# Two expert layers with their borders by token block, the next projection's first group in float32, and shorter chains ahead of the experts

**Trace summary.** How to read it: one execution, slowest core, us unless ns; L and a number is a source line. 1 busy time by engine, 2 the same in 40 slices (tenths; PEclk the granted TensorE clock), 3 DMA queues, 4 the chain that set the end, 5 groups by cost and what they waited for, 6 DMA issues and landing times.

```text
span 2306.9 us, 27205 instructions
## 1 busy us (share of the span) xinstructions
PE 2151.0 (93%) x10961; PEld 1436.2 (62%) x10961; DVE 1040.3 (45%) x1515; ACT 760.7 (33%) x1078; POOL 79.2 (3%) x104
## 2 busy tenths in 40 slices
PE   7889999998697999999869999989999999998999
PEld 6554333333385433333338888878888888877887
DVE  4920000001473000000147677757677676865775
ACT  4531111110263111111033335644434334554432
POOL 2000000000000000000010002000000000200000
PEclk9989999999997999999989999999999999999999
DMA  7279999999947999999976555235565555414551
GB/s 279 110 298 428 428 427 426 428 428 427 344 154 304 429 427 428 428 427 428 428 279 196 182 177 175 83 110 171 178 197 163 186 183 163 148 50 155 192 188 67
DMA packets 167224, 618.29 MB, mean 268 GB/s; under 512 B 7528, under 2 KB 116240, under 8 KB 142544
## 3 DMA queue, kind: packets, MB, share of 16 engines
q1 hardware_dynamic: 164656, 612.00, 69.0%
q0 software_dynamic: 2464, 4.84, 0.8%
HBM read 615.76 MB, written 1.05 MB: 267 GB/s over the span
## 4 chain that ended last, share of the span: by engine, by line
PE 74%; DMA 16%; DVE 6%; ACT 2%; DVEq 1%; issue 1%; ACTq 0%
PE W L2109 18%; DMA moe_own<-in_moe_w 16%; PE W L2295 13%; PE W L2296 6%; PE acc L1977 4%; PE acc L1978 4%; PE acc L1981 4%; PE W L1949 4%; PE W L1950 3%; PE W L1951 3%; PE W L2093 2%; PE W L2299 2%; PE acc L2102 2%; DVE w_lo L1191 1%; PE W L2298 1%
## 5 line engine op out<-in xcount | busy, mean ns | idle before, releaser
L1191 DVE TENSOR_TENSOR w_lo<-raw,w_hi 128x2048 fp32r<-128x2048 f32 (+2 forms) x206 | 451.7, 2197 | 205.8 <-ACT w_hi L735 196.5
L735 ACT ACTIVATE w_hi<-raw 128x2048 fp32r<-128x2048 f32 (+2 forms) x206 | 377.7, 1835 | 352.3 <-PE acc L1981 169.8
L2295 PE MATMUL W<-xT_both,w_hi 128*128 128x512 f32 x1232 | 441.7, 397 | 2.1 <-DVE xT_both L1217 2.1
L1495 DVE TENSOR_TENSOR hid<-W,hid 128x512 f32<-128x512 f32 x32 | 22.1, 692 | 739.7 <-PE W L2109 739.7
L2296 PE MATMUL W<-xT_both,w_lo 128*128 128x256 f32 x1232 | 345.2, 280 | 0.0
L2295 PEld LDWEIGHTS W<-xT_both,w_hi 128*128 128x128 f32 x1232 | 231.5, 188 | 52.7 <-issue 2.7
L2296 PEld LDWEIGHTS W<-xT_both,w_lo 128*128 128x128 f32 x1232 | 232.5, 189 | 7.8
L2109 PE MATMUL W<-moe_split,xe 128*64 128x512 f32 x672 | 152.3, 600 | 17.3 <-DMA moe_split<-in_moe_w 14.0
L1949 PE MATMUL W<-w_hi,xT_both 128*128 128x474 f32 (+1 forms) x400 | 155.4, 388 | 6.6 <-DVE w_lo L1191 4.8
L1950 PE MATMUL W<-w_lo,xT_both 128*128 128x474 f32 (+1 forms) x400 | 153.6, 384 | 0.0
L1951 PE MATMUL W<-w_hi,xT_both 128*128 128x474 f32 (+1 forms) x400 | 153.2, 383 | 0.0
(11 more groups left out here) (383 smaller groups left out, 2897.3 us busy)
## 6 DMA issues: line engine op xcount, KB each, us to landing
moe_own<-in_moe_w SPq DMA_DIRECT2D x60, 2048.0 KB, 31.9
moe_split<-in_moe_w SPq DMA_DIRECT2D x60, 2048.0 KB, 30.0
moe_raw<-in_moe_w SPq DMA_DIRECT2D x54, 2048.0 KB, 31.0
raw<-in_ffn_w_gate SPq DMA_DIRECT2D x44, 1024.0 KB, 5.3
raw<-in_ffn_w_up SPq DMA_DIRECT2D x44, 1024.0 KB, 5.3
raw<-in_ffn_w_down SPq DMA_DIRECT2D x44, 1024.0 KB, 5.0
moe_xt<-in_moe_w SPq DMA_DIRECT2D x18, 2048.0 KB, 33.3
raw<-in_w_in SPq DMA_DIRECT2D x32, 948.0 KB, 4.9
```

The costliest lines, as they stand in the source:

```text
L735: s.activation(w_hi[split_slot(c)][:, 0:cols], raw[slot_of(c)][:, 0:cols], ACT.Copy).then_inc(hi_ready, 1)
L1191: v.tensor_tensor(w_lo[split_slot(c)][:, 0:cols], raw[slot_of(c)][:, 0:cols], w_hi[split_slot(c)][:, 0:cols].bitcast(F32), ALU.subtract).t ...
L2295: t.matmul(wide, hi[:, cols], xT_both[:, kc].rearrange("p h t -> p (h t)"), start=(kc == 0), stop=False)
```

**Starting point.**

| what | value |
|---|---|
| median of 3 runs | 2311.47 us (2310.72 to 2311.89) |
| profiled execution, its own time | 2308.73 us |
| span of the profiled execution | 2306.9 us |
| TensorE matmul busy | 2151.0 us (93%) |
| VectorE busy | 1040.3 us (45%) |
| ScalarE busy | 760.7 us (33%) |
| HBM over the whole span | 615.76 MB read, 267 GB/s mean |
| DMA share and rate from 150 to 600 us | 0.99, 419 GB/s |
| DMA share and rate from 760 to 1200 us | 0.99, 414 GB/s |
| granted TensorE clock from 600 to 640 us | 0.87 |
| chain of work that ended last | PE 74%, DMA 16%, DVE 6%, ACT 2% |

**Reference program.**

```python
def first_block(x, ...):
    for layer in range(DEPTH):                      # DEPTH = 2
        if layer % 2 == 0:
            m = conv_mixer(x, ...)                  # 31-tap depthwise convolution, layer norm, silu, projections
        else:
            m = rglru_mixer(x, ...)                 # projection, 4-tap convolution, gates, linear recurrence
        x = layer_norm(ALPHA * x + m, ln1_g[layer], ln1_b[layer])
        f = moe(x, w_router, b_router, moe_w1[layer], moe_w3[layer], moe_w2[layer])
        x = layer_norm(ALPHA * x + f, ln2_g[layer], ln2_b[layer])
    return x

def route(...):                                     # the end of it; 4 groups of 4 experts
    probs = jax.nn.softmax(logits, axis=-1)
    pg = probs.reshape(t, N_EXPERT_GROUPS, EXPERTS_PER_GROUP)
    group_score = lax.top_k(pg, TOP_K)[0].sum(-1)
    g_sel = jnp.argmax(group_score, axis=-1)
    p_in = jnp.take_along_axis(pg, g_sel[:, None, None], axis=1)[:, 0]
    top_p, top_i = lax.top_k(p_in, TOP_K)
    gates = top_p / jnp.sum(top_p, axis=-1, keepdims=True)

def expert_block(args):
    xb, e = args
    hb = jax.nn.silu(xb @ w1[e]) * (xb @ w3[e])
    return hb @ w2[e]
```

**Patch.** Behind each expert layer the norm is computed for one token block after the other: the last expert's scatter signals when its first block is done, and VectorE's passes (subtract, scale, multiply by the gain, add the bias) are merged into two per block; GpSimd and ScalarE take no more part in applying it. The odd projection's first group of columns is computed in float32 straight from the raw slots and an unsplit transpose of x (`whole_xT`); the split of x follows for the other groups. Ahead of the experts: five more of the 31 convolution taps go to TensorE and ScalarE, the router's sums are spread over the taps, a weight split moves behind the silu, the router's softmax loses its division and several small passes, the first expert's chunk waits for half of its tokens, the third raw slot of the ring is fetched behind the two own slots, and in the odd mixer the second decay stands ahead of a copy and a split while the last halves come in two parts. The diff, without the lines that only renumber semaphores and without unchanged lines:

```diff
@@
-CONV_A_PE = 25
+CONV_A_PE = 30
+SUMS_FROM = 10
@@
-def projection(c0, w, groups, n, first=0, after_moe=None, order=range(KC)):
+def projection(c0, w, groups, n, first=0, after_moe=None, order=range(KC), whole=0):
...
+            if RAW_SLOTS <= i < RAW_SLOTS + whole:
+                sp.wait_ge(used, (c0 + (i - RAW_SLOTS + 1)).v)
@@
         fetch(second)
-    sp.wait_ge(lo_ready, last_split(third))
-    fetch(third)
     sp.wait_ge(*region_free)
...
         fetch(m)
+    sp.wait_ge(lo_ready, last_split(third))
+    fetch(third)
     sp.wait_ge(used, c_end)
@@
-projection(N(C_ODD_IN), A["odd_w_in"][0], 2 * D // 512, 512, 3, order=ODD_GROUPS)
+projection(N(C_ODD_IN), A["odd_w_in"][0], 2 * D // 512, 512, 3, order=ODD_GROUPS, whole=2)
...
-moe(1, C_ODD_OUT + OUT_CHUNKS, (od["gates"], 8), (od["done"], 2))
+moe(1, C_ODD_OUT + OUT_CHUNKS, (od["gates"], 8), (od["done"], 3))
@@
-    act.wait_ge(ln_mv, i + 1)
+    act.wait_ge(ln_mv, 3 * layer + 1)
...
-    act.wait_ge(ln_rs, i + 1)
+    act.wait_ge(ln_rs, layer + 1)
...
-def layer_norm(i, c_next=None):
-    if c_next is not None:
-        split(N(c_next), after_moe=i // 2)
-    act.wait_ge(ln_mv, i + 1)
-    s.activation(std[:], mv[:, :, 1], ACT.Sqrt, bias=lneps[:]).then_inc(ln_std, 1)
-    act.wait_ge(ln_rs, i + 1)
-    s.activation(x[:, 1, :], x[:, 1, :], ACT.Identity, bias=nmr[:, 1:2], scale=rstd[:, 1:2]).then_inc(ln_x1a, 1)
-    if c_next is not None:
-        for k in range(1, AHEAD - 1 if c_next == C_LAYERS else AHEAD):
-            split(N(c_next + k), after_moe=i // 2)
+def block_root(layer, b):
+    act.wait_ge(ln_mv, 3 * layer + b + 2)
+    s.activation(std[:, b:b + 1], mv[:, b, 1:2], ACT.Sqrt, bias=lneps[:]).then_inc(ln_std, 1)
@@
-    if i == 0:
-        split(N(C_EVEN_OUT + AHEAD))
@@
+split(N(C_EVEN_OUT + AHEAD))
@@
-    s.activation(prob[:], prob[:], ACT.Exp).then_inc(rt["exp"], 1)
+    for b in range(TB):
+        last = s.activation(prob[:, b, :], prob[:, b, :], ACT.Exp, bias=rmax[:, b:b + 1])
+    last.then_inc(rt["exp"], 1)
@@
+def whole_copies(b):
+
+    for h in range(2):
+        act.wait_ge(xt_ps, turned_already(N(2)) + 2 * b + h + 1)
+        s.activation(whole_xT[:, 4 * h:4 * h + 4, b * P:(b + 1) * P],
+                     acc[:, 2 * b + h, :].rearrange("p (k t) -> p k t", k=4), ACT.Copy).then_inc(ln_copied, 1)
+
 experts(0)
-layer_norm(1, C_ODD_IN)
-transposed(N(2))
+act.sem_inc(hi_ready, 1)
+act.sem_inc(hi_ready, 1)
+block_root(0, 0)
+whole_copies(0)
+split(N(C_ODD_IN + 2))
+block_root(0, 1)
+whole_copies(1)
+act.drain()
+for q in range(4):
+    s.activation(xT_hi[:, 2 * q:2 * q + 2, :], whole_xT[:, 2 * q:2 * q + 2, :], ACT.Copy).then_inc(xt_hi_s, 1)
 act.wait_ge(od["pad"], 1)
@@
 split(c + 9)
+decay(1)
 columns(3)
 split(c + 10)
-decay(1)
 gain(1)
@@
-layer_norm(3, C_LAYERS)
+split(N(C_LAYERS))
+block_root(1, 0)
+split(N(C_LAYERS + 1))
...
-def rms(call, at0, gain):
+def rms(call, at0, gain, between=None):
...
-    s.activation(xn[:, 0, own], x[:, 0, own], ACT.Square, scale=D ** -0.5, accum_out=squares[:, 0:1])
+    s.activation(sg[:].rearrange("p f t -> p (f t)"), x[:, 0, own], ACT.Square, scale=D ** -0.5, accum_out=squares[:, 0:1])
...
+    if between is not None:
+        between()
...
-    s.activation(xn[:, 1, own], x[:, 1, own], ACT.Square, scale=D ** -0.5, accum_out=squares[:, 2:3])
+    s.activation(sg[:].rearrange("p f t -> p (f t)"), x[:, 1, own], ACT.Square, scale=D ** -0.5, accum_out=squares[:, 2:3])
@@
-    rms(N(0, (l, 3)), N(0, (l, 2)), gain_of("ffn1_norm_2", l))
+    rms(N(0, (l, 3)), N(0, (l, 2)), gain_of("ffn1_norm_2", l), (lambda: block_root(1, 1)) if l == 0 else None)
@@
-def layer_norm(i, ready, count):
-    dve.wait_ge(ready, count)
-    for b in range(TB):
-        v.scalar_tensor_tensor(x[:, b, :], x[:, b, :], ALPHA, acc[:, 2 * b:2 * b + 2, :].rearrange("p a n -> p (a n)"),
-                               ALU.mult, ALU.add)
-    v.drain()
-    for b in range(TB):
-        for n in range(2):
-            v.bn_stats(stats[:, b, n, :], x[:, b, 512 * n:512 * (n + 1)])
-    v.drain()
-    for b in range(TB):
-        v.bn_aggr(mv[:, b, :], stats[:, b, :, :].rearrange("p a s -> p (a s)"))
+    v.drain()
+def norm_block(layer, b, done):
+    dve.wait_ge(*((me["sc"], NE * (layer + 1)) if b else (ln_acc0, 2 * layer + 2)))
+    v.scalar_tensor_tensor(x[:, b, :], x[:, b, :], ALPHA, acc[:, 2 * b:2 * b + 2, :].rearrange("p a n -> p (a n)"),
+                           ALU.mult, ALU.add)
+    v.drain()
+    for n in range(2):
+        v.bn_stats(stats[:, b, n, :], x[:, b, 512 * n:512 * (n + 1)])
+    v.drain()
+    v.bn_aggr(mv[:, b, :], stats[:, b, :, :].rearrange("p a s -> p (a s)"))
...
-    dve.wait_ge(ln_std, i + 1)
-    v.reciprocal(rstd[:], std[:])
-    v.drain()
-    v.scalar_tensor_tensor(nmr[:], mv[:, :, 0], -1.0, rstd[:], ALU.mult, ALU.mult)
-    v.drain().then_inc(ln_rs, 1)
-    v.tensor_scalar(x[:, 0, :], x[:, 0, :], mv[:, 0, 0:1], rstd[:, 0:1], ALU.subtract, ALU.mult)
-    v.drain()
-    dve.wait_ge(ln_in, 32 * (i + 1))
-    v.tensor_tensor(x[:, 0, :], x[:, 0, :], lng[:], ALU.mult)
-    v.drain()
-    v.tensor_tensor(x[:, 0, :], x[:, 0, :], lnb[:], ALU.add)
-    v.drain().then_inc(ln_x0, 1)
-    dve.wait_ge(ln_x1a, i // 2 + 1)
-    v.tensor_tensor(x[:, 1, 512:], x[:, 1, 512:], lng[:, 512:], ALU.mult)
-    v.drain()
-    v.tensor_tensor(x[:, 1, 512:], x[:, 1, 512:], lnb[:, 512:], ALU.add)
-    v.drain()
-    dve.wait_ge(ln_x1, i // 2 + 1)
-    if i == 3:
-        dve.sem_inc(rm["x0"], 1)
-        dve.sem_inc(rm["x1a"], 1)
-    dve.sem_inc(x_ready, 1)
+    if b == 0:
+        dve.wait_ge(ln_in, 64 * (layer + 1))
+    v.scalar_tensor_tensor(x[:, b, :], x[:, b, :], mv[:, b, 0:1], lng[:], ALU.subtract, ALU.mult)
+    dve.wait_ge(ln_std, 3 * layer + b + 2)
+    v.reciprocal(rstd[:, b:b + 1], std[:, b:b + 1])
+    v.drain()
+    v.scalar_tensor_tensor(x[:, b, :], x[:, b, :], rstd[:, b:b + 1], lnb[:], ALU.mult, ALU.add)
+    v.drain().then_inc(done, 1)
@@
 last.then_inc(ev["an"], 1)
-rest(N(C_EVEN_OUT + AHEAD))
 dve.wait_ge(ev["silu"], 1)
 v.tensor_tensor(xT_lo[:, 0:4, :], a2[:], xT_hi[:, 0:4, :].bitcast(F32), ALU.subtract).then_inc(ev["done"], 1)
+rest(N(C_EVEN_OUT + AHEAD))
 layer_norm_router(0, C_EVEN_OUT + OUT_CHUNKS)
-def top_ranks(values, greater, equal, out, n, groups):
+def top_ranks(values, both, out, n, groups):
...
     other, own = values.unsqueeze(2).to_broadcast(shape), values.unsqueeze(3).to_broadcast(shape)
+    greater, equal = both[:, :, :, 0:n], both[:, :, :, n:2 * n]
+    v.tensor_tensor(equal, other, own, ALU.is_equal)
     v.tensor_tensor(greater, other, own, ALU.is_gt)
-    v.tensor_tensor(equal, other, own, ALU.is_equal)
     v.drain()
...
     v.drain()
-    v.tensor_tensor(greater, greater, equal, ALU.add)
-    v.drain()
-    v.tensor_reduce(out, greater, AX, ALU.add)
+    v.tensor_reduce(out, both, AX, ALU.add)
     v.drain()
@@
-    v.tensor_tensor(prob[:], acc[:, 0, 0:TB * NE].rearrange("p (b e) -> p b e", b=TB), rstd[:].unsqueeze(2).to_broadcast(wide), ALU.mult)
-    v.drain()
-    v.tensor_tensor(prob[:], prob[:], router_fix[:], ALU.add)
-    v.drain()
-    v.tensor_reduce(rmax[:], prob[:], AX, ALU.max)
-    v.drain()
-    v.tensor_tensor(prob[:], prob[:], rmax[:].unsqueeze(2).to_broadcast(wide), ALU.subtract)
+    for b in range(TB):
+        v.scalar_tensor_tensor(prob[:, b, :], acc[:, 0, NE * b:NE * (b + 1)], rstd[:, b:b + 1], router_fix[:, b, :], ALU.mult, ALU.add)
+    v.drain()
+    v.tensor_reduce(rmax[:], prob[:], AX, ALU.max, negate=True)
...
-    v.tensor_reduce(rsum[:], prob[:], AX, ALU.add)
-    v.drain()
-    v.reciprocal(rsum[:], rsum[:])
-    v.drain()
-    v.tensor_tensor(prob[:], prob[:], rsum[:].unsqueeze(2).to_broadcast(wide), ALU.mult)
-    v.drain()
...
-    top_ranks(grouped, cmp[:], cmp2[:], rank[:].rearrange("p b (g c) -> p (b g) c", c=EPG), EPG, TB * NG)
+    top_ranks(grouped, cmp[:], rank[:].rearrange("p b (g c) -> p (b g) c", c=EPG), EPG, TB * NG)
+    v.scalar_tensor_tensor(chosen[:], rank[:], 1.5, prob[:], ALU.is_lt, ALU.mult)
...
-    v.tensor_tensor(chosen[:], prob[:], top2[:], ALU.mult)
-    v.drain()
...
-    top_ranks(gscore[:], gcmp[:], gcmp2[:], grank[:], NG, TB)
-    v.tensor_scalar(grank[:], grank[:], 0.5, None, ALU.is_lt)
-    v.drain()
-    v.tensor_tensor(top2[:].rearrange("p b (g c) -> p (b g) c", c=EPG), top2[:].rearrange("p b (g c) -> p (b g) c", c=EPG),
-                    grank[:].rearrange("p b g -> p (b g)").unsqueeze(2).to_broadcast([P, TB * NG, EPG]), ALU.mult)
+    top_ranks(gscore[:], gcmp[:], grank[:], NG, TB)
+    v.scalar_tensor_tensor(top2[:].rearrange("p b (g c) -> p (b g) c", c=EPG),
+                           grank[:].rearrange("p b g -> p (b g)").unsqueeze(2).to_broadcast([P, TB * NG, EPG]), 0.5,
+                           top2[:].rearrange("p b (g c) -> p (b g) c", c=EPG), ALU.is_lt, ALU.mult)
@@
-layer_norm(1, me["sc"], NE)
+norm_block(0, 0, ln_x0)
+norm_block(0, 1, x_ready)
...
-rest(N(C_ODD_IN))
-transposed(N(2))
-rest(N(C_ODD_IN + 1))
```

(112 more changed lines are left out.)

**Estimate beforehand.** DMA was taken to set the end of the expert layers, TensorE to bound everything behind the last border. The terms 5.5 + 11 + 4.5 = 21 us gave 2290 us, likely between 2281 and 2301.

**Outcome.** The edit saved 1.1% of the run time.

The kernel before took 2311.15 us (median, 2310.72 to 2311.89), the changed one 2284.57 us (2283.61 to 2288.28): 26.6 us less, a ratio of 0.9888 with a 95% interval of 0.9871 to 0.9905.

The account below looks back on a forecast made before the run.

Parts of the forecast that it names:

- An expert layer ends one first consumption plus a fixed stream later: Both expert layers: earlier first consumption shortens each one for one, by at most about 7 us (first) and 5 us (second).
- The front of the first layer: Ahead of the first expert layer: xe wait 1.51 us, router 1.8 us, convolution and moved split 2.2 us; 5.5 us.
- the convolution and the moved split: Ahead of the first layer: 2.2 us, with TensorE becoming the limit and most of VectorE's 4 us lost.
- The router: Ahead of the first expert layer: some eight router instructions fewer, estimated at 1.8 us.
- The border to the odd mixer: From x to the first projection matmul: TensorE starts some 10 us earlier, float32 matmuls about 14 us against 10.6; 5 us.
- The end of the odd mixer: Odd mixer: second decay no longer waits behind copy and split, halves in two parts, less low clock; 4 us.
- The second ring fills earlier: Ahead of the second expert layer: own slots no longer wait for the last split, so 12 us are mostly kept.
- Of 12 us won on the way to the second layer, 11 are kept: Border 5 us, odd mixer 4 us, router and xe 3.3 us; of these 12 us, 11 were counted.
- The last border: From x to the first FFN matmul: merged VectorE passes and overlap with the last scatter give 4.5 us.
- Everything behind is unchanged: Behind the last border: TensorE-bound and unchanged, no gain or loss counted.

**Why the prediction was right in direction and range, and where its sizes were off.**

The main cause, first: the program alternates two expert layers, which stream weights as fast as DMA goes, with serial stretches in which DMA is not full (share 0.33 from 60 to 110 us before, 0.62 from 640 to 760); the change shortens the serial stretches, and all of what it wins ahead of the first expert layer, most of what it wins ahead of the second, stays. In the profiled executions 7.6 us came from the part ahead of the first expert layer, 12.4 from the part between its last output and the update of x ahead of the second router, 3.7 from the second router, 2.6 from the last border (the norm and transposes between the second expert layer and the first FFN matmul); 3.8 went back in the second expert layer and 2.1 behind it.

Taken back alone, the parts cost 8.4 us (float32 group), 7.3 (end of the odd mixer), 5.4 (norm by block), 4.1 (router chain, and the first chunk waiting for half of xe, the gathered tokens), 3.6 (five taps) and 0.0 (fetch order): 28.8 in all against 26.6 measured for the whole. These single costs are differences of medians of four executions, in which the changed kernel alone spread over 4.7 us, and that the sum comes near the whole is partly luck: 7.3 and 5.4 come from a series of runs in which the kernel before took 1.75 us more, and are 5.5 and 3.6 against that one; the 3.6 of the taps can't be followed to the end in a trace.

The time forecast, 2290 us within 2281 to 2301, was 5.4 us above the 2284.57 measured. In the profiled executions the 20.3 us are close to the 21 forecast only because misses cancel: 7.6 us instead of 5.5 in front, 12.3 instead of 11 between the layers' last outputs, then 2.6 instead of 4.5, and 2.1 lost behind where nothing was forecast.

- **An expert layer ends one first consumption plus a fixed stream later, as long as the ring stands full ahead of it.** Right for the first layer. From the first expert matmul to the last output the first layer took 439.2 to 439.7 us in all eight kernels profiled, while its start moved between 152.1 and 161.9 us. With the old router chain back the first layer lost all of its 2.5 us, the second 0.5 of 2.6. In the second layer the same time ran from 439.6 us, with DMA's pause ahead of it, to 444.0 us without one; what sets the end there was not settled.
- **The front of the first layer, 5.5 us.** Measured 7.6. The term that was mis-sized is the convolution and the moved split, 2.2 us forecast and 5.25 measured. It was right that TensorE becomes the limit of the taps (their end moved by 1.6 us), but the clock behind them was left out: before, TensorE paused from 104 to 108 us and then worked at a granted clock of 0.50, the lower of its two levels, 1.2 of 2.4 GHz. With five taps given back alone the clock fell to 0.50 again, x ahead of the first router came 3.6 us later, 2 of them behind the convolution, and the kernel took 2288.20 us. The moved split and the spread router sums make the other 1.65 us. The Trainium skill, TensorE: Matmul & The Clock Gate, What's actually happening, says that "the default state is throttled, and activity releases the throttle"; the trace agrees, with 0.50 behind the pause and 1.00 where TensorE kept working. The router was forecast at 1.8 us and gave 1.4 (from the logits' last matmul to the next TensorE work 4.9 us instead of 6.2), and the gather behind it took 1.1 us longer.
- **The border to the odd mixer, 5 us.** Measured 4.25 at the first transposes of the projection's output (36.25 us behind the last expert output before, 32.00 after). TensorE does start 9.9 us earlier, and its 16 float32 matmuls take 15.9 us where the forecast had about 14 (5.6 for the first four, with a granted clock of 0.55 from 604 to 608 us, 10.3 for the other twelve). Neither part would have done it alone: with the float32 group taken back it is 35.48 us, with the norm run over both blocks 35.40, so each without the other wins 0.8.
- **The end of the odd mixer, 4 us.** The largest miss: 8.2 measured (12.4 less 4.25), and 8.5 when this part alone was put back, with 2291.83 us. The forecast counted the copy and the split ahead of the decay, and too little for what follows it. The decay's table load came 5.2 us earlier, what follows it up to the matmuls gave 0.8, and 2.5 more came because TensorE no longer ran dry, got the last halves in two parts and did the next matmuls at 1.00 instead of 0.50. Of the 8.5 us the second expert layer gives 3.3 back, so 5.2 are left at its last output. The same ScalarE chain holds table loads of 1.28 us each. The Trainium skill, ScalarE: Activation LUTs, What ACT_TABLE_LOAD costs, gives about 1283 ns for the load itself, and the trace agrees; it adds about 1380 ns of drain to every switch, and this chain has none (a load from 667.47 to 668.75 us, the next activation at 668.76).
- **The second ring fills earlier because the own slots no longer wait for the last split.** Not seen in the time: with the fetches in their old order the filling began 2.2 us later counted from x, and the kernel took 2284.57 us, the same. With the change the filling began 18 us earlier (683.62 against 701.69 us), and nearly all of that because the mixer ended earlier.
- **Of 12 us won on the way to the second layer, 11 are kept.** The sum came out at 12.3 us (from last output to last output 563.6 us instead of 575.9), from 16.1 won and 3.8 returned; that it lies so near 11 is luck in part, since both what was won (12 forecast) and what was returned (1 forecast) were larger. The giving back was seen but taken too small: DMA's pause ahead of the second layer, 0.42 busy from 740 to 744 us before, was used up.
- **The last border, 4.5 us.** Measured 2.6. With both blocks normed in step the transposes came as early (14.9 us behind the last expert output against 15.2), so the block order gives nothing; what is left are the merged passes, which no run put back. The block order gives nothing because the transposes there wait for VectorE's second block in any case.
- **Everything behind is unchanged.** In instructions, yes; in time it is 2.1 us longer in the profiled executions, which takes back most of the last border's 2.6 us there. From the second layer's last output to the end the profiled kernels lie between 1127.0 and 1132.6 us, with the granted clock of the first attention mixer going from 0.97 down to 0.91. The profiled pair is 20.3 us apart and the medians are 26.6; in which stretch the 6 us lie was not settled.

**What to carry to other kernels.**

Where weights stream through a ring, look at the DMA share around the first consumption: while it is low, each us taken off the chain ahead comes back in full (2.5 of 2.5 here); where it is near 1 already, count on less. Count a shorter chain on VectorE or ScalarE together with the pause it leaves on TensorE, since the pauses of a few us that disappeared here gave 2.0 and 2.5 us more, with the granted clock at 1.00 instead of 0.50. Two measures that both bring one engine's start forward should be tried together: here each alone won 0.8 us, both 4.25. And follow a part's gain to the end of the program before it is booked: of 8.5 us in one stretch 5.2 were left one stage later.

**What the runs showed of the hardware that was not expected.**

Where the granted clock falls differs from execution to execution in a stretch that no edit touches. Between 132 and 144 us the router's 32 matmuls run in bursts. In six kernels whose engines run the same code up to there (one fetches the ring's slots in the other order) they took 4.56 us (the changed kernel, granted clock 0.57 from 136 to 140 us), 3.49, 3.49, 4.87, 4.94 and 5.05 us. With 25 taps they took 3.58 us, so nothing in this says that the taps matter for it.

The 3.6 us that x came later with 25 taps shrank to 1.8 us at the first expert matmul: the router matmuls gave back 1.0 us, the choice of experts 0.3, the gather behind it 0.5 (6.11 against 6.61 us; 5.49 before the change). Of the 8.4 us that the split first group cost, 3.4 were in its own stretch and 3.45 in the profiled execution's attention and FFN layers, which that edit does not touch. An edit of 1 or 2 us is therefore better read from its own stretch than from the time of the kernel.
